# Sums of squares for the q and k norms of the even layer: one fp32 matmul becomes two one-pass matmuls on a rounded part and a rest part

## The chip, the cores and the metric

The kernel runs on one core of one Trainium2 chip. The metric is device time in microseconds (us) of one execution. Engines are named as the profile names them: PE is TensorE's matmul side, PEld its weight loads, DVE is VectorE, ACT is ScalarE, POOL is GpSimd, SP is the engine that issues the DMAs.

## The reference, cut to what matters

The program is one inference step of a two-layer trunk over 640 tokens (128 prompt, 512 sample), with 1024 features. The even layer has one combined input projection; a part of it, `qkv_b`, goes through a short convolution and SiLU, and its q and k heads (4 of each, 128 features per head) are divided by their L2 norm per token before the DeltaNet mixer:

```python
def l2norm(x):
    xf = x.astype(jnp.float32)
    return (xf * lax.rsqrt(jnp.sum(xf * xf, axis=-1, keepdims=True) + EPS)).astype(x.dtype)

# in even_mixer
qa, ka, va, qkv_b, gate_b, ab = jnp.split(h @ w_in, cuts, axis=-1)
qkv_b = jax.nn.silu(dwconv_centred(qkv_b, conv_w))
qb, kb, vb = jnp.split(qkv_b, [B_QK, 2 * B_QK], axis=-1)
qb = l2norm(qb.reshape(bsz, seq, B_HEADS, B_DK))
kb = l2norm(kb.reshape(bsz, seq, B_HEADS, B_DK))
```

## The kernel before

**Tiling.** Activations are kept transposed: features on the 128 partitions, the 640 tokens along the free dimension, processed as two halves of 320 (`HW`). A projection is done in blocks of 128 output features. All large matmuls split each fp32 operand into a part rounded to fp32r (`_hi`) and the rest (`_lo`), and add three products hi·hi, lo·hi, hi·lo; on fp32r operands each product is one record per half in the trace. For block n, ACT writes `w_hi` (`hi(n)`), DVE subtracts it from the raw weights to get `w_lo` (`w_rest(n)`, line L1345, 128x1024), and PE runs `proj(n)` (line L1982: 8 input chunks x 3 products x 2 halves = 48 matmuls). Two slots of weights are used in turn, so `hi(n)` waits until `proj(n - 2)` is done (`proj_done`).

**The even input projection** has blocks 0 to 22. Blocks 0 to 11 make `qkv_b`, block 12 (`E_AB`) the gate columns, blocks 13 to 18 (`E_QA` = 13) q, k and v of the attention, 19 to 22 the output gate. ACT works through the same numbers in its own loop: at step n it waits for `proj(n)`, then does `hi(n + 2)`, then copies block n out of PSUM.

**The L2 norms** are woven into blocks 12 to 17. There are 8 chunks (4 q heads, 4 k heads), two per block:

- ACT squares chunk c into `sq` (`l2_square`, L915). Chunks 0 and 1 at step 12, chunk c + 2 inside `l2_root(c)`.
- PE sums each chunk's squares over the partitions: a matmul with a matrix of ones (`l2_stat`, whose matmul is in `stat`, L2003). It runs directly behind `proj(14)` for chunks 0 and 1, behind `proj(15)` for 2 and 3, behind `proj(16)` for 4 and 5, behind `proj(17)` for 6 and 7. The operands are plain fp32, and the trace has two records for each such matmul.
- ACT takes the inverse root (`l2_root`, Ln at L921 and Exp at L923).
- DVE multiplies chunk c of `qkv_b` by it (L1562). DVE's loop over c has `w_rest(16 + c // 2)` ahead of every even chunk.

**Order.** There is no scheduler. Each engine's program is written out by hand in its own block and runs in the order written; semaphores with fixed counts join the engines. PE's order here is `proj(n)`, the two `l2_stat`, `proj(n + 1)`. The semaphore `norm_sq` counts ACT's squares, `norm_sum` DVE's steps of a norm, `norm_stat` PE's matmuls of a norm. `of(kind, tag, n)` gives the semaphore and its count for step n of a norm.

Of the kernel before, what the change touches and what calls it, by code (L numbers as in the profile page):

```python
# [20 lines left out]
ALU = mybir.AluOpType  # L21
ACT = mybir.ActivationFunctionType
AX_X = mybir.AxisListType.X
F32 = mybir.dt.float32
F32R = mybir.dt.float32r

P = 128
# [4 lines left out]
TW = 640  # L32
HW = TW // 2
# [75 lines left out]
def build(nc, a, outs):  # L109
# [14 lines left out]
    def S(name):  # L124
        if name not in sems:
            sems[name] = stack.enter_context(nc.semaphore(name))
        return sems[name]
# [6 lines left out]
    def of(kind, tag, n):  # L134

        before = NORMS[:[name for name, _, _ in NORMS].index(tag)]
        if kind in ("stat", "ln", "rstd"):

            base = sum(s for name, _, s in before if kind != "stat" or not name.startswith("pre"))
        elif kind == "sq":  # L140
            base = sum(k for _, k, _ in before)
        elif kind == "sum":
            base = sum(k for name, k, s in before if s == 1 and not name.startswith("pre"))
        return S(f"norm_{kind}"), base + n


# [17 lines left out]
    def region(n):  # L164
        o = at[0]
        at[0] += al(n)
        return o

    def place(name, shape, off, dt=F32):
        return nc.alloc_sbuf_tensor_at(name, [P] + shape, dt, offset=BASE + 4 * off)  # L170
# [4 lines left out]
    R_F = region(KD * TW)  # L175
# [8 lines left out]
    R_SCS = region(KD * 32)  # L184
    R_T = region(6 * al(TW))
    R_A = region((NT + 3) * P + 16 + SAMPLE)
    assert BASE + 4 * at[0] <= nc.sbuf_usable_end, (BASE + 4 * at[0], nc.sbuf_usable_end)

    X = place("x_t", [KD, TW], R_X)
# [11 lines left out]
    PA = [[place(f"pre_gain{l}{i}", [16], R_MOD + 192 + 16 * (2 * l + i)) for i in range(2)] for l in range(2)]  # L201
    PG = [[place(f"post_gain{l}{i}", [16], R_MOD + 256 + 16 * (2 * l + i)) for i in range(2)] for l in range(2)]

    EPSC = place("eps", [8], R_EPS)

    def tslot(name, i, shape=None):
# [3 lines left out]
    SQ = [tslot("sq0", 0), tslot("sq1", 1)]  # L210
# [13 lines left out]
    RESH = [place(f"w_out_hi{s}", [KD, P], R_G + 2 * KD * P * s, F32R) for s in range(6)]  # L224
    RESL = [place(f"w_out_lo{s}", [KD, P], R_G + 2 * KD * P * s + KD * P, F32R) for s in range(6)]
    XN = place("x_unit", [KD, TW], R_F)
    YR = [place(f"y_rows{t}", [D], R_H + D * t) for t in range(NT)]

    U = [tslot("u0", 0), tslot("u1", 1)]
# [13 lines left out]
    QKV = place("qkv_b", [12, TW], R_G + 6 * TW)  # L243
# [99 lines left out]
    def bank(b, n=512, p=P):  # L343
        return PS[0:p, b * 512:b * 512 + n]
# [11 lines left out]
    IDENT, ONES = const(C_ID), const(C_ONES)  # L356
# [163 lines left out]
    def tk(g):  # L520

        return slice(HW * g, HW * g + HW)
# [39 lines left out]
    with stack:  # L562
# [192 lines left out]
        def _(act):  # L755
# [143 lines left out]
            for k in range(KD):  # L899
                act.wait_ge(S("h_scaled"), k // 2 + 1)  # L900
                for c, c0, c1 in CONDS:
                    last = act.activation(XN[:, k, c0:c1], XN[:, k, c0:c1], ACT.Identity, bias=MOD[0][:, 2 * k + c:2 * k + c + 1],
                                          scale=PA[0][0][:, 2 * k + c:2 * k + c + 1])
# [7 lines left out]
            def l2_square(c):  # L911
                act.wait_ge(S("e_silu"), 12)
                if c >= 2:
                    act.wait_ge(*of("stat", "l2", c - 1))
                act.activation(SQ[c % 2][:, :], QKV[:, c, :], ACT.Square).then_inc(S("norm_sq"), 1)  # L915

            def l2_root(c):
# [23 lines left out]
            for n in range(23):  # L941
                act.wait_ge(proj_done, n + 1)
                if n + 2 < N0_EVEN_OUT:
                    hi(n + 2)
                b = 2 * (n % 2)
                if n < E_AB:
                    if n >= 2:

                        act.wait_ge(S("e_conv"), 4 * (n - 1))
                        act.wait_ge(S("e_silu"), n - 1)  # L950
                    act.activation(halves(U[n % 2][:, :]), pair(b), ACT.Copy).then_inc(S("e_u"), 1)
                    act.activation(halves(Y[n % 2][:, :]), pair(b), ACT.Copy,
                                   scale=VC[:, V_ECONV + 12 + n:V_ECONV + 13 + n]).then_inc(evac_a, 1)
                elif n == E_AB:
                    act.activation(halves(AB[0:16, :]), pair(b, p=16), ACT.Copy).then_inc(evac_a, 1)
                elif n < E_GATE:
                    act.activation(halves(QA[:, n - E_QA, :]), pair(b), ACT.Copy).then_inc(evac_a, 1)
                else:
                    act.activation(halves(SG[:, n - E_GATE, :]), pair(b), ACT.Silu).then_inc(evac_a, 1)
                if 1 <= n <= 12:  # L960
                    act.wait_ge(S("e_conv"), 4 * n)
                    act.activation(QKV[:, n - 1, :], Y[(n - 1) % 2][:, :], ACT.Silu).then_inc(S("e_silu"), 1)
                if n == E_AB:
                    act.preload_act_table_set("natural_log_exp_and_others")
                    l2_square(0)
                    l2_square(1)
                if n == E_QA:
                    gate_exps()
                if E_QA < n <= E_QA + 4:
                    for c in (2 * (n - E_QA) - 2, 2 * (n - E_QA) - 1):  # L970
                        l2_root(c)
                if n == E_QA + 5:
                    act.wait_ge(S("decay_sums"), 1)
                    act.activation(EB[:, :], GC[:, :], ACT.Exp).then_inc(S("gate_exp"), 1)
                    act.activation(EK[:, :], GT[:, :], ACT.Exp).then_inc(S("gate_exp"), 1)
                if n >= E_GATE:
                    for t in range(2 * (n - E_GATE), min(2 * (n - E_GATE) + 2, NT)):
                        k_rows(t)
# [13 lines left out]
            for r in range(NT):  # L992
# [14 lines left out]
                for c in range(2):  # L1007
                    act.wait_ge(*both("a_ready", c, r + 1))
                    for b in range(2):
                        last = act.activation(DB[c][half(b), :, :], DA[c][half(b), :, half(b)], ACT.Copy)  # L1010
# [12 lines left out]
                for c in range(2):  # L1023
# [3 lines left out]
                    for h in range(4):  # L1027
                        last = act.activation(VB[c][:, h, :], VTOK[:, t, h, :], ACT.Copy, scale=BETA[:, g0 + h:g0 + h + 1])
# [4 lines left out]
                for c in range(2):  # L1033
# [4 lines left out]
                    for b in range(2):  # L1038
                        last = act.activation(RS[c][half(b), :, half(b)], RB[c][half(b), :, :], ACT.Copy)
# [42 lines left out]
            for u, (t, h) in enumerate(ALLU):  # L1082
                s = u % 2
# [247 lines left out]
        def _(dve):  # L1331
# [8 lines left out]
            def w_rest(n, slot=None, k=None):  # L1340

                slot = n % 2 if slot is None else slot
                k = BL[n][1] if k is None else k
                dve.wait_ge(w_hi, n + 1)
                dve.tensor_tensor(WL[slot][:, 0:k, :], RAW[slot][:, 0:k, :], WH[slot][:, 0:k, :].bitcast(F32),  # L1345
                                  ALU.subtract).then_inc(w_lo, 1)
# [191 lines left out]
                taps(y, u, vcol(V_ECONV, c), vcol(V_ECONV + 24, c), "e_conv", 4 * c)  # L1538


            w_rest(E_AB + 2)
            w_rest(E_QA + 2)
            dve.wait_ge(S("ab_turned"), NT)
# [2 lines left out]
            for t in range(NT):  # L1546
                last = dve.tensor_tensor(gates(ZG)[:, t], abv(0)[:, t], DTB[:, :].rearrange("p (d h) -> p d h", d=2), ALU.add)
# [7 lines left out]
            for t in range(NT):  # L1555
                last = dve.tensor_tensor(G[:, 8 * t:8 * t + 8], G[:, 8 * t:8 * t + 8], EAL[:, :], ALU.mult)
            last.then_inc(S("log_decay"), 1)
            for c in range(8):
                if c % 2 == 0:
                    w_rest(E_QA + 3 + c // 2)  # L1560
                dve.wait_ge(*of("rstd", "l2", c + 1))
                dve.scalar_tensor_tensor(QKV[:, c, :], QKV[:, c, :], P ** -0.5 if c < 4 else 1.0,  # L1562
                                         [ACC, RST][c % 2][:, :], ALU.mult, ALU.mult).then_inc(S("l2_done"), 1)
# [75 lines left out]
            for r in range(NT):  # L1639
                n0, t0, e = LEVELS * r, (LEVELS - 1) * r, int(r == 0)  # L1640
                for c in range(2):
# [6 lines left out]
                    if r > 0:  # L1648
                        for h in range(4):
                            q0 = BANK_A[c] * 512 + P * h  # L1650
                            last = dve.scalar_tensor_tensor(ST[c][:, h, :], ST[c][:, h, :], ELC[c][:, h:h + 1],
                                                            PS[:, q0:q0 + P], ALU.mult, ALU.add)
                        last.then_inc(S("state_done"), 1)
                for c in range(2):
# [5 lines left out]
                    for h in range(4):  # L1660
                        last = dve.scalar_tensor_tensor(DA[c][:, h, :], PS[:, BANK_A[x] * 512 + P * h:BANK_A[x] * 512 + P * h + P],
                                                        BETA[:, g0 + h:g0 + h + 1], DQ[c][:, h, :], ALU.mult, ALU.mult)
                    last.then_inc(S("a_ready"), 1)
                dve.wait_ge(*both("a_ready", 1, r + 1))
                for b in range(2):
                    last = dve.tensor_tensor(BS[1][half(b), :, :], DA[1][half(b), :, half(b)],
                                             level_const(LEVELS - 1)[half(b), :, :], ALU.mult)
# [8 lines left out]
                for lv in range(1, LEVELS - 1):  # L1676
                    s = 1 << lv
# [97 lines left out]
            for u, (t, h) in enumerate(ALLU):  # L1775
                s = u % 2
# [198 lines left out]
        def _(pe):  # L1975
# [24 lines left out]
            def stat(sem, src, b=4):  # L2000

                for hf in range(2):
                    last = pe.matmul(bank(b + hf, HW), ONES, src[:, hf * HW:(hf + 1) * HW], start=True, stop=True)  # L2003
                last.then_inc(sem, 1)
# [227 lines left out]
            def l2_stat(c):  # L2232
                if c == 1:
                    pe.wait_ge(S("gate_z"), 1)
                if c >= 2:
                    pe.wait_ge(*of("ln", "l2", c - 1))
                pe.wait_ge(*of("sq", "l2", c + 1))
                stat(S("norm_stat"), SQ[c % 2], 4 + 2 * (c % 2))

            def kv_turn(t):  # L2240
                for kind, sem in ((1, "k_tok"), (2, "v_tok")):
# [105 lines left out]
            for r in range(NT):  # L2347
# [37 lines left out]
                for lv in range(LEVELS - 1):  # L2385
                    n, s = n0 + lv, 1 << lv
# [404 lines left out]
```

## Time and profile before

| | us |
|---|---|
| median of 3 runs | 1910.53 |
| lowest, highest | 1908.95, 1911.67 |
| the profiled execution, device time | 1908.85 |
| span of the profiled execution (first to last instruction) | 1907.1 |
| PE busy | 1817.7 (95%) |
| DVE busy | 979.5 (51%) |
| ACT busy | 825.1 (43%) |

The profiled execution took 1.75 us more than its span, and 1.68 us less than the median of the runs. PE busy time is the union of its records, whose ends are modelled. "PEclk" is TensorE's granted clock, in parts of 2.4 GHz.

### The profile page before, as it was taken

The page shows a single profiled execution, that of the slowest core. Times are in us where ns is not written, and L with a number is a line of the kernel's source. Part 1 is how long each engine was busy: PE and PEld are TensorE (multiplying, and loading weights), DVE is VectorE, ACT ScalarE, POOL GpSimd, SP SyncE. Part 2 cuts the span into 40 slices and gives each one's busy share as a digit, 9 for nine tenths or more (in the row PEclk, how much of TensorE's full clock was granted, in tenths as well). Part 3 has the DMA queues.
Part 4 walks back from the last instruction along what each step waited for, and adds up shares of the span by engine and source line. Part 5 has one row for each costly group of instructions (what it writes and reads, how often), then busy time and mean ns, then how long its engine had stood idle before and what let it go on. Part 6 is the DMA issues. An engine that isn't in the chain of part 4 may idle for free. (4 is left out here: it accounts for less than half of the span.)

```text
span 1907.1 us, 36617 instructions
## 1 busy us (share of the span) xinstructions
PE 1817.7 (95%) x14838; PEld 1675.9 (88%) x14838; DVE 979.5 (51%) x1808; ACT 825.1 (43%) x1420; POOL 55.7 (3%) x57
## 2 busy tenths in 40 slices
PE   5999999898899999999999999999999999999998
PEld 3999866667799999999999887776899999999997
DVE  4443355566746655235556743344366553255555
ACT  4545422225746544124445654343465442244453
POOL 0000122220000000000000000000000000000000
PEclk9999999999999999999999999999999999999999
DMA  7222377651021223222234311111211222122243
GB/s 283 67 62 67 105 230 226 205 181 57 1 71 45 75 68 94 72 66 69 75 97 140 95 44 31 28 32 31 67 45 56 77 81 85 55 77 77 81 135 116
DMA packets 244483, 170.24 MB, mean 89 GB/s; under 512 B 20778, under 2 KB 230924, under 8 KB 243212
## 3 DMA queue, kind: packets, MB, share of 16 engines
q1 hardware_dynamic: 244364, 168.55, 29.7%
q8 instruction: 88, 1.44, 0.3%
q14 instruction: 31, 0.25, 0.0%
HBM read 165.08 MB, written 3.44 MB: 88 GB/s over the span
## 5 line engine op out<-in xcount | busy, mean ns | idle before, releaser
L763 ACT ACTIVATE w_hi<-w_raw 128x1024 fp32r<-128x1024 f32 (+4 forms) x187 | 198.6, 1062 | 542.8 <-PE ps L1982 422.8
L1345 DVE TENSOR_TENSOR w_lo<-w_raw,w_hi 128x1024 fp32r<-128x1024 f32 (+4 forms) x191 | 234.2, 1227 | 361.6 <-ACT w_hi L763 361.2
L1982 PE MATMUL ps<-h_hi,w_hi 128*128 128x320 f32 x1648 | 377.4, 310 | 4.1 <-ACT conv L1171 2.4
L1982 PE MATMUL ps<-h_hi,w_lo 128*128 128x320 f32 x1648 | 375.5, 309 | 0.0
L1982 PE MATMUL ps<-h_lo,w_hi 128*128 128x320 f32 x1648 | 375.3, 309 | 0.0
L1982 PEld LDWEIGHTS ps<-h_hi,w_hi 128*128 128x128 f32 x1648 | 275.5, 188 | 5.7 <-ACT conv L1171 2.9
L1982 PEld LDWEIGHTS ps<-h_lo,w_hi 128*128 128x128 f32 x1648 | 275.6, 188 | 0.0
L1982 PEld LDWEIGHTS ps<-h_hi,w_lo 128*128 128x128 f32 x1648 | 275.4, 188 | 0.0
L2058 PE MATMUL ps<-g_hi,w_hi 128*128 128x320 f32 x352 | 110.0, 313 | 3.5 <-DVE g_lo L1825 2.4
L2058 PE MATMUL ps<-g_lo,w_hi 128*128 128x320 f32 x352 | 108.8, 309 | 0.0
L2058 PE MATMUL ps<-g_hi,w_lo 128*128 128x320 f32 x352 | 108.7, 309 | 0.0
L1351 DVE SCALAR_TENSOR_TENSOR conv<-u,vec_cols,conv 128x511 f32<-128x511 f32 x200 | 101.3, 548 | 13.2 <-ACT conv L1171 11.5
L1355 DVE SCALAR_TENSOR_TENSOR conv<-u,vec_cols,conv 128x511 f32<-128x511 f32 x200 | 100.9, 547 | 0.2 <-DVE conv L1351 0.2
L2058 PE MATMUL ps<-h_hi,w_out_hi 128*128 128x320 f32 x288 | 90.2, 313 | 0.0
L2058 PE MATMUL ps<-h_lo,w_out_hi 128*128 128x320 f32 x288 | 89.0, 309 | 0.0
L2058 PE MATMUL ps<-h_hi,w_out_lo 128*128 128x320 f32 x288 | 89.0, 309 | 0.0
L1176 ACT ACTIVATE g_hi<-gated 128x640 f32 (+1 forms) x44 | 32.6, 741 | 106.3 <-DVE gated L1823 106.3
L2058 PEld LDWEIGHTS ps<-g_hi,w_hi 128*128 128x128 f32 x352 | 66.1, 188 | 4.8 <-DVE g_lo L1825 2.9
L1171 ACT ACTIVATE conv<-ps,vec_cols 128x640 f32<-128x640 f32 x88 | 69.3, 787 | 0.0
L2058 PEld LDWEIGHTS ps<-g_lo,w_hi 128*128 128x128 f32 x352 | 66.1, 188 | 0.2
L2058 PEld LDWEIGHTS ps<-g_hi,w_lo 128*128 128x128 f32 x352 | 66.1, 188 | 0.0
L1843 DVE COPY f_t<-ps 128x640 f32 (+1 forms) x16 | 13.2, 825 | 98.3 <-PE ps L1982 80.5
(355 smaller groups left out, 3299.0 us busy)
## 6 DMA issues: line engine op xcount, KB each, us to landing
w_raw<-in_ffn_w_up SPq DMA_DIRECT2D x88, 512.0 KB, 3.8
w_mod_raw<-in_w_mod SPq DMA_DIRECT2D x80, 512.0 KB, 4.6
w_raw<-in_ffn_w_down SPq DMA_DIRECT2D x48, 704.0 KB, 4.7
w_raw<-in_ev_w_in SPq DMA_DIRECT2D x18, 512.0 KB, 3.8
w_mod_first<-in_w_mod SPq DMA_DIRECT2D x8, 1024.0 KB, 16.1
w_raw<-in_ev_w_out SPq DMA_DIRECT2D x8, 512.0 KB, 4.3
w_raw<-in_od_w_out SPq DMA_DIRECT2D x8, 512.0 KB, 4.3
w_raw<-in_od_w_kv_up SPq DMA_DIRECT2D x24, 128.0 KB, 2.3
```

What stands on the lines that cost most here:

```text
L763: act.activation(WH[slot][:, 0:k, :], RAW[slot][:, 0:k, :], ACT.Copy).then_inc(w_hi, 1)
L1171: act.activation(halves(Y[b][:, :]), pair(b0 + 2 * slot), ACT.Copy, scale=vcol(v0 + b * FCH, j)).then_inc(evac_a, 1)
L1176: act.activation(row(Gh, j), GP[:, :], ACT.Copy).then_inc(S("g_hi_written"), 1)
L1345: dve.tensor_tensor(WL[slot][:, 0:k, :], RAW[slot][:, 0:k, :], WH[slot][:, 0:k, :].bitcast(F32), ALU.subtract).then_inc(w_lo, 1)
L1351: dve.scalar_tensor_tensor(y[:, c0 + 1:c1], u[:, c0:c1 - 1], w_before, y[:, c0 + 1:c1], ALU.mult, ALU.add).then_inc(S(signal), 1)
L1355: dve.scalar_tensor_tensor(y[:, c0:c1 - 1], u[:, c0 + 1:c1], w_after, y[:, c0:c1 - 1], ALU.mult, ALU.add).then_inc(S(signal), 1)
L1843: dve.tensor_copy(halves(row(F, m)), pair(2 * slot)).then_inc(evac_v, 1)
L1982: last = pe.matmul(out, w_of(k, wi), x_of(k, xi, i), start=(k == 0 and p == 0), stop=(k == ks - 1 and p == 2))
L2058: last = pe.matmul(out, w[wi][:, k, :], x[xi][:, k, tk(g)], start=(k == 0 and p == 0), stop=(k == ks - 1 and p == 2))
```

## The change

Each of ACT's squares is written twice: first rounded to fp32r (`l2_sq_hi`), then in full (`sq`). DVE subtracts the one from the other (`l2_rest`, a 128x640 subtraction) into `l2_sq_lo`, in fp32r too. PE waits for that subtraction (`norm_sum`) in place of the square (`norm_sq`), and sums the two parts with two fp32r matmuls per half against a copy of the ones in fp32r, which ACT makes once. The counts of `norm_sum` are moved for the norms that come after. The new buffers lie in a region that is free at that time, the ones in 128 more columns.

```diff
@@ of() @@
         elif kind == "sum":
-            base = sum(k for name, k, s in before if s == 1 and not name.startswith("pre"))
+            base = sum(k for name, k, s in before if name != "on" and not name.startswith("pre"))
...
+    ONESR = place("ones_fp32r", [P], R_ONES, F32R)
...
+    SQH = [place(f"l2_sq_hi{s}", [TW], R_F + TW * s, F32R) for s in range(2)]
+    SQL = [place(f"l2_sq_lo{s}", [TW], R_F + TW * (2 + s), F32R) for s in range(2)]
@@ ACT @@
                 if c >= 2:
                     act.wait_ge(*of("stat", "l2", c - 1))
+                act.activation(SQH[c % 2][:, :], QKV[:, c, :], ACT.Square)
                 act.activation(SQ[c % 2][:, :], QKV[:, c, :], ACT.Square).then_inc(S("norm_sq"), 1)
...
                 if n == E_AB:
                     act.preload_act_table_set("natural_log_exp_and_others")
+                    act.activation(ONESR[:, :], ONES, ACT.Copy)
                     l2_square(0)
                     l2_square(1)
@@ DVE @@
+            def l2_rest(c):
+
+                dve.wait_ge(*of("sq", "l2", c + 1))
+                dve.tensor_tensor(SQL[c % 2][:, :], SQ[c % 2][:, :], SQH[c % 2][:, :].bitcast(F32), ALU.subtract).then_inc(S("norm_sum"), 1)
+
...
             last.then_inc(S("log_decay"), 1)
+            l2_rest(0)
+            l2_rest(1)
             for c in range(8):
                 if c % 2 == 0:
                     w_rest(E_QA + 3 + c // 2)
+                    if c >= 2:
+                        l2_rest(c)
+                        l2_rest(c + 1)
                 dve.wait_ge(*of("rstd", "l2", c + 1))
@@ PE @@
                 if c >= 2:
                     pe.wait_ge(*of("ln", "l2", c - 1))
-                pe.wait_ge(*of("sq", "l2", c + 1))
-                stat(S("norm_stat"), SQ[c % 2], 4 + 2 * (c % 2))
+                pe.wait_ge(*of("sum", "l2", c + 1))
+                for hf in range(2):
+                    out = bank(4 + 2 * (c % 2) + hf, HW)
+                    pe.matmul(out, ONESR[:, :], SQH[c % 2][:, tk(hf)], start=True, stop=False)
+                    last = pe.matmul(out, ONESR[:, :], SQL[c % 2][:, tk(hf)], start=False, stop=True)
+                last.then_inc(S("norm_stat"), 1)
```

On DVE, from the last step of the gates to the scaling of chunk 3, the order before is this (L1345 makes the rest part of a block's weights, of blocks 16 and 17 here; L1562 scales a chunk by its inverse norm):

```order
L1556 TENSOR_TENSOR log_decay<-log_decay,neg_exp_a_log 128x8 x5
L1345 TENSOR_TENSOR w_lo_59<-w_raw_55,w_hi_57 128x1024
L1562 SCALAR_TENSOR_TENSOR qkv_b<-qkv_b,sq_sum 128x640
L1562 SCALAR_TENSOR_TENSOR qkv_b<-qkv_b,rstd 128x640
L1345 TENSOR_TENSOR w_lo_60<-w_raw_56,w_hi_58 128x1024
L1562 SCALAR_TENSOR_TENSOR qkv_b<-qkv_b,sq_sum 128x640
L1562 SCALAR_TENSOR_TENSOR qkv_b<-qkv_b,rstd 128x640
```

The same piece of DVE's order in the changed kernel, where L1351 and L1578 are the two lines above, L1550 is the new subtraction, `sq` the full square, `l_sq_hi` its rounded part and `l_sq_lo` the rest:

```order
L1567 TENSOR_TENSOR log_decay<-log_decay,neg_exp_a_log 128x8 x5
L1550 TENSOR_TENSOR l_sq_lo_110<-sq_75,l_sq_hi_108 128x640
L1550 TENSOR_TENSOR l_sq_lo_111<-sq_76,l_sq_hi_109 128x640
L1351 TENSOR_TENSOR w_lo_59<-w_raw_55,w_hi_57 128x1024
L1578 SCALAR_TENSOR_TENSOR qkv_b<-qkv_b,sq_sum 128x640
L1578 SCALAR_TENSOR_TENSOR qkv_b<-qkv_b,rstd 128x640
L1351 TENSOR_TENSOR w_lo_60<-w_raw_56,w_hi_58 128x1024
L1550 TENSOR_TENSOR l_sq_lo_110<-sq_75,l_sq_hi_108 128x640
L1550 TENSOR_TENSOR l_sq_lo_111<-sq_76,l_sq_hi_109 128x640
L1578 SCALAR_TENSOR_TENSOR qkv_b<-qkv_b,sq_sum 128x640
L1578 SCALAR_TENSOR_TENSOR qkv_b<-qkv_b,rstd 128x640
```

Chunks 0 and 1 are subtracted ahead of the weights of block 16; chunks 2 and 3 behind the weights of block 17 (and so 4 and 5 behind those of block 18, 6 and 7 behind those of block 19).

On PE, at the end of `proj(15)` (L1982) and the start of `proj(16)`, before:

```order
L1982 MATMUL ps<-h_lo,w_hi_58 128x320 x2
L1982 MATMUL ps<-h_hi,w_lo_60 128x320 x2
L2003 MATMUL ps<-sq_74,consts 128x320 x2
L2003 MATMUL ps<-sq_75,consts 128x320 x2
L1982 MATMUL ps<-h_hi,w_hi_57 128x320 x2
L1982 MATMUL ps<-h_lo,w_hi_57 128x320 x2
```

And in the changed kernel, where L1998 is the projection's line:

```order
L1998 MATMUL ps<-h_hi,w_lo_60 128x320 x2
L2256 MATMUL ps<-l_sq_hi_108,ones_fp32r 128x320
L2257 MATMUL ps<-l_sq_lo_110,ones_fp32r 128x320
L2256 MATMUL ps<-l_sq_hi_108,ones_fp32r 128x320
L2257 MATMUL ps<-l_sq_lo_110,ones_fp32r 128x320
L2256 MATMUL ps<-l_sq_hi_109,ones_fp32r 128x320
```

The place of the sums between the projections is the same; there are eight one-pass matmuls for four fp32 ones.

## Rows read from the trace of the kernel before

**Rows 1.** Page, part 1: busy time (us), share of the span, instructions.
```profile
PE 1817.7 (95%) x14838; PEld 1675.9 (88%) x14838; DVE 979.5 (51%) x1808; ACT 825.1 (43%) x1420; POOL 55.7 (3%) x57
```

**Rows 2.** Waits in 130 to 195 us: who waited for whom, us, times, longest.
```profile
DVE w_lo L1345 <- ACT w_hi L763: 34.0, 8, 5.8
ACT w_hi L763 <- PE ps L1982: 28.6, 8, 4.6
```

**Rows 3.** PE timeline behind blocks 14 and 15: start us, us, engine line op.
```profile
154.32 2.31 PE L2003 MATMUL ps<-sq,consts 128*128 128x320 f32 x8
...
163.51 2.31 PE L2003 MATMUL ps<-sq,consts 128*128 128x320 f32 x8
165.42 0.70 PE L1982 MATMUL ps<-h_hi,w_hi 128*128 128x320 f32 x2
165.95 0.45 PE L1982 MATMUL ps<-h_lo,w_hi 128*128 128x320 f32 x2
166.24 0.46 PE L1982 MATMUL ps<-h_hi,w_lo 128*128 128x320 f32 x2
```

**Rows 4.** ACT timeline, the gates and the stage behind block 15.
```profile
143.50 1.37 ACT L915 ACTIVATE sq<-qkv_b 128x640 f32<-128x640 f32 x2
146.96 1.06 ACT L763 ACTIVATE w_hi<-w_raw 128x1024 fp32r<-128x1024 f32 x1 [2.09 <-PE ps L1982]
...
163.79 1.06 ACT L763 ACTIVATE w_hi<-w_raw 128x1024 fp32r<-128x1024 f32 x1 [3.37 <-PE ps L1982]
```

**Rows 5.** DVE timeline, end of the gates to the stage behind block 15.
```profile
152.16 0.47 DVE L1556 TENSOR_TENSOR log_decay<-log_decay,neg_exp_a_log 128x8 f32<-128x8 f32 x5
...
164.88 1.23 DVE L1345 TENSOR_TENSOR w_lo<-w_raw,w_hi 128x1024 fp32r<-128x1024 f32 x1 [4.23 <-ACT w_hi L763]
...
192.44 1.23 DVE L1345 TENSOR_TENSOR w_lo<-w_raw,w_hi 128x1024 fp32r<-128x1024 f32 x1 [4.87 <-ACT w_hi L763]
193.58 0.26 DVE L1567 COPY decay_sum<-ps 128x20 f32<-128x20 f32 x2
```

**Rows 6.** By line, lines L1530 and L906: ns min/median/max.
```profile
L1530 DVE TENSOR_TENSOR h_lo<-x_unit,h_hi x8: 820/825/827, 45.1 to 56.5; 128x640 fp32r<-128x640 f32 x8
L906 ACT ACTIVATE h_hi<-x_unit x8: 737/738/742, 42.7 to 55.7; 128x640 fp32r<-128x640 f32 x8
```

**Rows 7.** Chain of waits and PE timeline near the end: a wait of PE for DVE.
```profile
1814.56 0.04 issue
...
1814.60 0.41 PE L2058 MATMUL ps<-g_hi,w_hi 128*128 128x320 f32 x1 [1.36 <-DVE g_lo L1825]
1814.86 0.31 PE L2058 MATMUL ps<-g_lo,w_hi 128*128 128x320 f32 x1
```

**Rows 8.** PE timeline: three idle times in brackets, in us, of PE.
```profile
237.50 0.95 PE L2195 MATMUL ps<-w_mod_raw,silu_c 128*32 128x256 f32 x8 [2.16 <-DMA w_mod_raw<-in_w_mod]
339.05 0.25 PE L2431 MATMUL ps<-t_blocks,level_z 64*64 64x32 f32 x2 [1.49 <-issue]
1072.21 0.78 PE L2037 MATMUL ps<-f_sq_sum,consts 128*128 128x320 f32 x2 [2.25 <-ACT f_sq L801]
```

**Rows 9.** Windows: us, PE busy (x), PEclk, DMA share, GB/s.
```profile
237.00:238.00 1.00, 0.50 (x8) 0.85 0.66 209
238.00:239.00 1.00, 1.00 (x30) 0.50 0.63 217
...
241.00:242.00 1.00, 1.00 (x17) 0.95 0.79 172
...
1070.00:1072.00 2.00, 0.00 (x0) 1.00 0.16 48
1072.00:1074.00 2.00, 1.78 (x8) 1.00 0.04 8
```

**Rows 10.** Waits of SP's queue, and of PE after 195 us, for DMAs.
```profile
SPq L627 <- PE ps L1982: 29.7, 1, 29.7
...
PE ps L2195 <- DMA w_mod_raw<-in_w_mod: 4.9, 5, 2.2
```

More of the change, by code:

```diff
@@ L186, in build @@
     R_A = region((NT + 3) * P + 16 + SAMPLE)
+    R_ONES = region(P)
     assert BASE + 4 * at[0] <= nc.sbuf_usable_end, (BASE + 4 * at[0], nc.sbuf_usable_end)
```

## The prediction, made before the changed kernel ran

> **What bounds the kernel now.** I read the page's busy times first: PE is busy for 95% of the span, no other engine for more than 51% [rows 1]. So time is won or lost where PE's own chain becomes shorter or longer. Then I read the waits of 130 to 195 us, where the norms lie. PE is in none of the long ones. ACT waits for PE (28.6 us in 8 waits), and DVE waits for ACT (34.0 us in 8 waits) [rows 2]. The order of the chain is the point: PE finishes a block, ACT then rounds the weights of the block after next, DVE then makes their rest part, and PE needs the result only one block later. Here the change makes PE wait for DVE within the same block. Last I read the timelines of PE, ACT and DVE behind one block, and what the granted clock does behind an idle PE.
>
> **The matmuls.** Behind block 15 the sums start at 163.51. The next projection's second pair starts at 165.95, and its pairs follow each other every 0.29 us (165.95, 166.24) [rows 3]. So at full rate the projection begins in effect at 165.95 - 0.29 = 165.66, and the four fp32 matmuls take 2.15 us. One fp32r matmul of the same 128x320 shape takes half a pair, 0.147 us. The eight new ones take 8 x 0.147 = 1.17 us. Each of the four groups thus saves 0.98 us of PE, 3.9 us in all, if nothing waits. There is no row with the new operands; they have the projection's type and shape, so I take its rate, with 0 to 1.2 us per group as bounds.
>
> The Trainium skill bears on this term (FP8 and Floating Point Precision, TensorE Precision Notes): a true fp32 matmul passes the array four times. By that and the row's 0.147 us, a group before would be 16 x 0.147 = 2.35 us and the saving 1.18 us, which would take 0.8 us off the total below. The trace does not quite agree (2.15 us, 3.7 passes' worth), and the row is used.
>
> **ACT.** It gets one copy of 128x128 and eight more squares. A 128x640 write in fp32r takes 0.74 us against 0.72 for the square of before [rows 4, 6]. At step 12 its squares ended at 143.50 + 1.37 = 144.87; with the copy (about 0.25, estimated as a part of a 0.74 us write) and two more squares (at most 1.48) they end by 146.6, ahead of the next work at 146.96 [rows 4]. In the stage behind block 14, two more squares take 1.5 us out of the 3.37 us for which ACT stood idle until 163.79 [rows 4]. ACT costs nothing; without that cover it would cost up to 1.5 us a stage.
>
> **DVE, chunks 0 and 1.** Their subtractions stand behind the last step of the gates (152.16 + 0.47) [rows 5]. A subtraction of 128x640 into fp32r takes 0.825 us [rows 6], and an instruction starts 0.09 us before the record of the one ahead of it ends (192.44 + 1.23 = 193.67 against 193.58) [rows 5]. So they run 152.54 to 153.37 and 153.28 to 154.10. PE comes for them at 154.32 [rows 3]: ready, by 0.2 us. Group one gains 0.98 us.
>
> **DVE, chunks 2 to 7: the new wait.** Chunk 2's square has been ready since before block 15 ended, but its subtraction stands in DVE's order behind the rest part of block 17's weights. That one waits for ACT's rounded part of block 17, and ACT starts it only when `proj(15)` is done, since both use one slot. PE's next instruction behind `proj(15)` waits for the subtraction. Queued behind that waiting instruction are all of `proj(16)` and what follows; ACT's roots and DVE's scaling wait in their turn. Counted from 163.51:
>
> - DVE starts block 17's rest part at 164.88 and ends it at 166.11 [rows 5], so subtraction 2 runs from 166.02 to 166.85 and subtraction 3 from 166.76 to 167.58.
> - PE starts 0.04 us after DVE's end, and its first matmul behind an idle time is followed by the next after 0.26 us in place of 0.147 [rows 7]. Chunk 2's four run from 166.89, with issue slots to 167.59.
> - Chunk 3's four are released at 167.62 and take 0.59 us, to 168.21; with some 0.04 for the short gap, `proj(16)` begins at 168.25.
>
> Before it was 165.66. So the group now costs 2.59 us more. The same happens behind blocks 16 and 17: the same instructions in the same order. Three times 2.59 is 7.77, less 0.98 for group one: **+6.8 us**. Bounds for one of the three: +2.4 (a group's saving at its bound of 1.2 in place of 0.98) to +2.9 (both restarts slow, 0.3 us more), so +6.0 to +7.9 in all.
>
> Nothing later takes this up. After it, PE waits for DMAs for only 4.9 us, at the mod weights; and SP issues the DMAs ahead of those only after waiting 29.7 us for PE's last projection [rows 10]. They move with PE.
>
> **The clock.** PE is now idle from about 163.7 to 166.89, 3.2 us, three times. The trace before has no idle time this long after the start-up. After one of 2.16 us the granted clock was at half (1.2 of 2.4 GHz) for about 3.4 us: 0.85 in 237 to 238, 0.50 in the next three, 0.95 in 241 to 242; after 1.49 us at 339 it fell as well; after 2.25 us at 1072, between dense projections, it stayed at full [rows 8, 9]. So a gap of 3.2 us in dense projections is longer than anything here, and what an idle of over 2 us does went either way. A fall of 3.4 us costs 1.7 us where dense matmuls fill it, less where it starts within the idle time: 1.3 to 1.7, I take 1.65. Of three gaps I take two to bring a fall, the share in which the three rows did: **+3.3 us**. The bounds are 0 and 3 x 1.7 = 5.1.
>
> **The sum.** 6.8 + 3.3 = +10.1 us. On the profiled execution this is 1908.85 + 10.1 = 1918.95. It lies 1.68 us under the median of the runs, so the forecast in the median is 1910.53 + 10.1 = 1920.6.
>
> **The rivals.**
>
> - *The saving alone.* If the subtractions came in time, -3.9 us: 1906.6. Chunks 0 and 1 do. For chunks 2 to 7 this would need DVE to reach the subtraction before ACT has rounded block 17's weights; the written order forbids it. It decides whether DVE's place is ahead of or behind the weights.
> - *Only the wait, no fall of the clock.* +6.8: 1917.3. For it: the 2.25 us at 1072 with the clock at full.
> - *Every gap brings the clock down.* +6.8 + 5.1 = +11.9: 1922.4. For it: 3.2 us is longer than the idle times that brought it down. The Trainium skill speaks for this one (TensorE: Matmul & The Clock Gate, Why this matters for your kernels): a long idle gap between bursts of matmuls sends the array back to the half clock. The trace agrees at 237 us and does not at 1072.
> - *Later waits take up a part.* If the mod weights' DMAs ran by their own time, up to 4.9 us of the delay would vanish: +1.9 to +5.2 by the two sums, 1912.4 to 1915.7. Against it: their queue waits for PE.
> - *The wait is dearer than that*, ACT ending a stage late, so that the next block's rounded weights and with them the subtraction come later still: over +13, 1923.6 and more. ACT's idle 3.37 us speaks against it.
>
> **How the numbers follow.** Chances: forecast (wait, and some falls) 0.55; wait without falls 0.18; all falls full 0.12; the saving alone 0.04; partly taken up 0.06; dearer 0.05. The range reaches from the wait without falls at its lower bound, 1917.3 - 0.8 - 0.8 for the spread of the runs (their lowest lies 1.6 under the median), to the full falls with the upper bound of the wait, 1922.4 + 1.1: 1915.7 to 1923.5, which takes in the first three and leaves out 0.15, or a little more at the edges. A measurement of this kernel can tell about 0.2% (3.8 us) from no change. Faster by more: 0.04. Within it: 0.06. Slower by more: 0.90.
>
> **What the profile after would show.** Eight matmuls at 0.15 us in each group. Behind block 14 no idle time. Behind blocks 15, 16 and 17 an idle time of PE of about 3.2 us each, ended by DVE's subtraction, and a second, tiny one ahead of the second chunk. DVE's subtraction at 0.83 us, right behind the rest part of the weights. Granted clock at half for about 3.4 us behind some of the gaps. The distance from the start of the sums behind block 15 to those behind block 16, 9.19 us before (four stages alike), becomes 11.8, or up to 13.5 with a fall. The prediction is wrong if PE does not wait there, if idle time at the mod weights shrinks, or if the clock never falls.

## The result and the profile after

| | before | changed |
|---|---|---|
| median of 5 runs, us | 1910.47 | 1920.54 |
| lowest, highest | 1905.89, 1911.67 | 1919.15, 1924.02 |
| the profiled execution, device time | 1908.85 | 1920.54 |
| its span | 1907.1 | 1918.7 |

The ratio is 1.0064, with a 95% interval from 1.0052 to 1.0077: 12.2 us slower (9.9 to 14.7). That ratio is not the one of the two medians, which are 10.1 us apart. Its matmuls save 3.9 us of TensorE, as the first experiment shows, and it lost more than twice that.

The page's busy times of the changed kernel, which answer to [rows 1]:

```profile
PE 1820.8 (95%) x14838; PEld 1680.0 (88%) x14838; DVE 984.0 (51%) x1816; ACT 830.9 (43%) x1429; POOL 55.7 (3%) x57
```

They hardly differ from before. DVE has its eight subtractions and ACT its nine writes; PE, which should have been less busy, is 3.1 us busier: 1.2 us of that lie in the stretch of the norms (144.50 against 143.26 us), where 3.9 us of work were saved and part of the rest ran at half clock. Shares of busy time don't show what happened. The waits of 130 to 205 us in the changed kernel do (us in total, times, longest; they answer to [rows 2]):

```profile
DVE w_lo L1351 <- ACT w_hi L767: 33.3, 8, 6.0
ACT w_hi L767 <- PE ps L1998: 26.1, 8, 5.8
...
PE ps L2256 <- DVE l_sq_lo L1550: 9.9, 3, 3.3
```

The third line is new: PE waits three times for DVE's subtraction, 3.3 us each. PE's timeline behind block 14, then behind blocks 15 and 16 (start us, us, engine line op, in brackets the idle time ahead; they answer to [rows 3]):

```profile
153.38 0.30 PE L2256 MATMUL ps<-l_sq_hi,ones_fp32r 128*128 128x320 f32 x1
153.52 0.31 PE L2257 MATMUL ps<-l_sq_lo,ones_fp32r 128*128 128x320 f32 x1
...
154.54 0.46 PE L1998 MATMUL ps<-h_hi,w_hi 128*128 128x320 f32 x2
...
165.06 0.60 PE L2256 MATMUL ps<-l_sq_hi,ones_fp32r 128*128 128x320 f32 x1 [3.31 <-DVE l_sq_lo L1550]
165.46 0.47 PE L2257 MATMUL ps<-l_sq_lo,ones_fp32r 128*128 128x320 f32 x1
...
179.59 0.39 PE L2256 MATMUL ps<-l_sq_hi,ones_fp32r 128*128 128x320 f32 x1 [3.31 <-DVE l_sq_lo L1550]
179.82 0.31 PE L2257 MATMUL ps<-l_sq_lo,ones_fp32r 128*128 128x320 f32 x1
...
180.33 0.39 PE L2256 MATMUL ps<-l_sq_hi,ones_fp32r 128*128 128x320 f32 x1
...
180.99 0.45 PE L1998 MATMUL ps<-h_hi,w_hi 128*128 128x320 f32 x2
```

The first group is what the change wanted: eight matmuls from 153.38 to 154.54, 1.16 us, with no wait. In the others PE stands still for 3.31 us first. The records behind the wait at 165.06 are 0.27 us apart (0.47 us long), those behind the one at 179.59 mostly 0.15 us apart: the former ran at half clock.

DVE's timeline in the same stage shows what PE waited for (it answers to [rows 5]):

```profile
151.62 1.55 DVE L1550 TENSOR_TENSOR l_sq_lo<-sq,l_sq_hi 128x640 fp32r<-128x640 f32 x2
...
162.95 1.23 DVE L1351 TENSOR_TENSOR w_lo<-w_raw,w_hi 128x1024 fp32r<-128x1024 f32 x1 [2.62 <-ACT w_hi L767]
164.09 1.55 DVE L1550 TENSOR_TENSOR l_sq_lo<-sq,l_sq_hi 128x640 fp32r<-128x640 f32 x2
...
178.63 1.55 DVE L1550 TENSOR_TENSOR l_sq_lo<-sq,l_sq_hi 128x640 fp32r<-128x640 f32 x2
```

And ACT's, where L920 writes the full squares of chunks 2 and 3 and L767 rounds the weights of block 17:

```profile
157.30 0.72 ACT L920 ACTIVATE sq<-qkv_b 128x640 f32<-128x640 f32 x1
...
160.01 0.72 ACT L920 ACTIVATE sq<-qkv_b 128x640 f32<-128x640 f32 x1
161.87 1.06 ACT L767 ACTIVATE w_hi<-w_raw 128x1024 fp32r<-128x1024 f32 x1 [1.14 <-PE ps L1998]
```

DVE stood idle for 2.62 us until 162.95, although chunk 2's square was ready from 158.02 and chunk 3's from 160.73, because the weights' rest part stood first in its order and waited for ACT. ACT's rounding of the weights waited for the block that PE had just finished.

The granted clock around the first wait, in windows of 1 us (us, PE busy (x), PEclk, DMA share, GB/s; they answer to [rows 9]):

```profile
163.00:164.00 1.00, 0.00 (x0) 1.00 0.00 0
164.00:165.00 1.00, 0.00 (x0) 0.70 0.00 0
165.00:166.00 1.00, 0.94 (x4) 0.50 0.52 105
...
170.00:171.00 1.00, 1.00 (x5) 0.50 0.00 0
171.00:172.00 1.00, 1.00 (x7) 0.89 0.00 0
```

The clock was at half (1.2 of 2.4 GHz) from about 164.4 to 171.1, some 6.8 us, and again for 3.4 us from 191.7. Behind the wait that ended at 179.59 it stayed at full.

**Where the 11.6 us of span went.** I cut each trace at matmuls that all kernels have. In this table a stretch is the difference of two record starts, in us:

| stretch, from and to | before | changed |
|---|---|---|
| to the first projection matmul | 46.09 | 45.16 |
| the norms' stretch: first projection matmul to the first matmul on the decays | 144.98 | 156.16 |
| to the first matmul of the DeltaNet stage | 34.18 | 34.18 |
| DeltaNet and attention, to a wait of the first FFN (640.80 before) | 415.55 | 414.66 |
| from there to 1072.21 before | 431.41 | 431.43 |
| to 1152.49 | 80.28 | 81.39 |
| to 1461.42 | 308.93 | 310.47 |
| to 1898.67 | 437.25 | 436.88 |

The norms' stretch has +11.18 us of the +11.66 at the last cut. Most of what differs beside it goes with falls of the granted clock that came in one execution and not in the other: the 1.1 us by 1082 and the 1.5 us by 1164 are two such falls in the changed kernel's trace, and DeltaNet and attention has one fall there against two before. The start differs without that: it takes 44.23 to 46.09 us in the traces of all kernels here. These few us by chance are a part of the scatter of the runs, and the reason why the experiments below are read by this stretch as well as by their medians. They are not all of it: of the runs of the kernel before, one with a mean granted clock of 0.998 took 1912.11 us and one with 0.992, on the same chip, 1910.02.

PE's waits for the mod weights in the changed kernel, behind 195 us (us in total, times, longest; it answers to [rows 10], where they are 4.9 us):

```profile
PE ps L2211 <- DMA w_mod_raw<-in_w_mod: 5.6, 5, 2.8
```

### The profile page after: what moved, and what is told of

Its sections match the earlier page's. It is cut to its first block and busy times, and to the rows that moved or that the text cites. A ratio compares the mean times of both kernels' runs of the same rounds, so it can differ in the third digit from the quotient of the medians.

```text
span 1918.7 us, 36634 instructions
## 1 busy us (share of the span) xinstructions
PE 1820.8 (95%) x14838; PEld 1680.0 (88%) x14838; DVE 984.0 (51%) x1816; ACT 830.9 (43%) x1429; POOL 55.7 (3%) x57
## 5 line engine op out<-in xcount | busy, mean ns | idle before, releaser
L767 ACT ACTIVATE w_hi<-w_raw 128x1024 fp32r<-128x1024 f32 (+4 forms) x187 | 198.5, 1061 | 543.4 <-PE ps L1998 421.9
L1351 DVE TENSOR_TENSOR w_lo<-w_raw,w_hi 128x1024 fp32r<-128x1024 f32 (+4 forms) x191 | 234.1, 1227 | 362.9 <-ACT w_hi L767 362.4
L1998 PE MATMUL ps<-h_hi,w_hi 128*128 128x320 f32 x1648 | 377.4, 310 | 4.1 <-ACT conv L1177 2.4
L1998 PE MATMUL ps<-h_lo,w_hi 128*128 128x320 f32 x1648 | 376.4, 310 | 0.0
L1998 PE MATMUL ps<-h_hi,w_lo 128*128 128x320 f32 x1648 | 376.2, 310 | 0.0
L1998 PEld LDWEIGHTS ps<-h_hi,w_hi 128*128 128x128 f32 x1648 | 276.4, 188 | 5.0 <-ACT conv L1177 2.9
L1998 PEld LDWEIGHTS ps<-h_lo,w_hi 128*128 128x128 f32 x1648 | 276.4, 188 | 0.0
L1998 PEld LDWEIGHTS ps<-h_hi,w_lo 128*128 128x128 f32 x1648 | 276.4, 188 | 0.0
L1357 DVE SCALAR_TENSOR_TENSOR conv<-u,vec_cols,conv 128x511 f32<-128x511 f32 x200 | 101.2, 548 | 13.3 <-ACT conv L1177 11.6
```

The lines of the kernel that those rows point to most:

```text
L767: act.activation(WH[slot][:, 0:k, :], RAW[slot][:, 0:k, :], ACT.Copy).then_inc(w_hi, 1)
L1357: dve.scalar_tensor_tensor(y[:, c0 + 1:c1], u[:, c0:c1 - 1], w_before, y[:, c0 + 1:c1], ALU.mult, ALU.add).then_inc(S(signal), 1)
L1998: last = pe.matmul(out, w_of(k, wi), x_of(k, xi, i), start=(k == 0 and p == 0), stop=(k == ks - 1 and p == 2))
```

## The experiments

All were timed against the kernel before on the same chip. "Stretch" is the norms' stretch of the table above, in each kernel's own trace.

### The subtraction ahead of the weights

```diff
                 if c % 2 == 0:
                     w_rest(E_QA + 3 + c // 2)
-                    if c >= 2:
-                        l2_rest(c)
-                        l2_rest(c + 1)
                 dve.wait_ge(*of("rstd", "l2", c + 1))
                 dve.scalar_tensor_tensor(QKV[:, c, :], QKV[:, c, :], P ** -0.5 if c < 4 else 1.0,
                                          [ACC, RST][c % 2][:, :], ALU.mult, ALU.mult).then_inc(S("l2_done"), 1)
+                if c + 2 < 8:
+                    l2_rest(c + 2)
```

> Edit to the changed kernel: DVE's subtraction of chunk c + 2 stands right behind the scaling of chunk c, ahead of the next block's weights, in place of behind them. Theory (the place of the subtraction in DVE's order makes PE wait): PE's three idle times of 3.31 us go, each of the four groups keeps its saving of 0.98 us, so 3.9 us less than the kernel before: 1906.6 us where the kernel before has 1910.5, and no granted clock at half between 150 and 200 us. Rival (the new work itself costs: eight more squares on ACT, six more subtractions beside them, the pairs of matmuls): still 7 to 10 us more than before, 1917 to 1921 us.

Measured: 1901.55 us (median of 12) against 1908.15 (25), ratio 0.9965 [0.9952, 0.9977]. The stretch was 141.08 us, 3.90 less than before, and this is the theory's number. Its PE timeline has no wait there, the granted clock stays at full from 150 to 200 us, and DVE's subtractions lie in idle time of DVE (the first two lines are DVE, the others PE):

```profile
158.03 0.82 DVE L1550 TENSOR_TENSOR l_sq_lo<-sq,l_sq_hi 128x640 fp32r<-128x640 f32 x1 [0.43 <-ACT sq L920]
160.73 0.83 DVE L1550 TENSOR_TENSOR l_sq_lo<-sq,l_sq_hi 128x640 fp32r<-128x640 f32 x1 [0.43 <-ACT sq L920]
```

```profile
161.57 0.31 PE L2255 MATMUL ps<-l_sq_hi,ones_fp32r 128*128 128x320 f32 x1
...
169.78 0.31 PE L2255 MATMUL ps<-l_sq_hi,ones_fp32r 128*128 128x320 f32 x1
```

From one group to the next it is 8.21 us now, 9.19 before [rows 3]: 0.98 us saved per block. With the same work on every engine and only six instructions of DVE in another place, the loss became a gain. The median, however, was 6.6 us under before, more than the 3.9 expected (by the ratio 6.7, from 4.4 to 9.2); that is taken up at the end.

### The wait without the new matmuls

```diff
                 pe.wait_ge(*of("sum", "l2", c + 1))
-                for hf in range(2):
-                    out = bank(4 + 2 * (c % 2) + hf, HW)
-                    pe.matmul(out, ONESR[:, :], SQH[c % 2][:, tk(hf)], start=True, stop=False)
-                    last = pe.matmul(out, ONESR[:, :], SQL[c % 2][:, tk(hf)], start=False, stop=True)
-                last.then_inc(S("norm_stat"), 1)
+                stat(S("norm_stat"), SQ[c % 2], 4 + 2 * (c % 2))
```

> Edit to the changed kernel: PE still waits for DVE's subtraction, but then sums the full squares with the old fp32 matmuls; the subtraction's result is not used. Theory (the wait costs, not the matmuls): behind blocks 15 to 17 the first sum starts 3.47 us after the projection as in the changed kernel, two chunks of 1.07 us follow, and 2.15 us of before are taken off: +3.5 us for each of three, +10.4 us, and 0 to 5 us for the clock, about +13.7 us: 1924 us (1920.9 to 1926). Rival (the one-pass pairs are what is slow): near the kernel before, 1910 to 1914 us.

Measured: 1923.71 us (5) against 1908.15, ratio 1.0072 [1.0051, 1.0094]. PE waited as before, with the old matmuls behind:

```profile
165.12 4.08 PE L2019 MATMUL ps<-sq,consts 128*128 128x320 f32 x8 [3.31 <-DVE l_sq_lo L1550]
179.54 4.61 PE L2019 MATMUL ps<-sq,consts 128*128 128x320 f32 x8 [3.31 <-DVE l_sq_lo L1550]
195.24 3.97 PE L2019 MATMUL ps<-sq,consts 128*128 128x320 f32 x8 [3.31 <-DVE l_sq_lo L1550]
```

The eight records took 2.31 us at full clock [rows 3] and about 4 us here, at half. The loss needs no new matmul, only the wait.

### The new work without the wait

```diff
                 if c >= 2:
                     act.wait_ge(*of("stat", "l2", c - 1))
+                    act.wait_ge(*of("sum", "l2", c - 1))
                 act.activation(SQH[c % 2][:, :], QKV[:, c, :], ACT.Square)
...
-                pe.wait_ge(*of("sum", "l2", c + 1))
+                pe.wait_ge(*of("sq", "l2", c + 1))
```

with the old matmuls in place of the new ones, as in the experiment above.

> Edit to the changed kernel: all of ACT's and DVE's new work stays (ones, rounded squares, subtractions in the changed places), but PE waits for the full square only and sums it with the old fp32 matmuls, as before the change. ACT waits for the subtraction of chunk c before it overwrites its rounded square, which has long been done. Theory (ACT's and DVE's additions are hidden): as the kernel before, 1910.5 us within 1.5, with no idle time of PE between 150 and 200 us. Rival (the additions cost by themselves): 3 us or more above before.

Measured: 1908.84 us (12) against 1908.15, ratio 0.9997 [0.9984, 1.0010]; the stretch was 144.97 us against 144.98, and PE had no idle time in it. Nine more writes of ACT and eight more subtractions of DVE cost nothing.

### The gap filled with matmuls

```diff
                 if E_QA < n <= E_QA + 4:
+                    if n > E_QA + 1:
+                        pe.wait_ge(*evacuated(n - 1))
+                        keep_busy(2 * ((n + 1) % 2), 7)
                     for c in (2 * (n - E_QA) - 2, 2 * (n - E_QA) - 1):
                         l2_stat(c)
```

> Edit to the changed kernel: ahead of the sums behind blocks 15, 16 and 17 PE runs seven fp32 matmuls of 256 columns on constants, about 0.45 us each, 3.1 us of the 3.31 in which it would be idle; their result is overwritten. The wait for DVE stays as it is. Theory (a third of the loss is the granted clock that falls behind the idle time): the wait alone is left, 3 x 2.7 - 1.0 = +7.2 us: 1917.7 us, with the clock at full between 150 and 200 us in every run. Rival (the clock has no part in it and the wait itself costs all of the 10 us): 1920.5 us.

The added `pe.wait_ge` is for the bank that the filling matmuls overwrite; they start at 161.48, right behind the projection, so it costs nothing there.

Measured: 1917.57 us (8) against 1908.15, ratio 1.0046 [1.0031, 1.0061]. The stretch was 152.18 us, 7.20 over before. Behind the filling matmuls the wait for DVE is 0.29 us, the sums start as late as in the changed kernel, and the clock stays at full (PE timeline, then windows):

```profile
161.48 3.18 PE L2197 MATMUL ps<-consts 128*128 128x256 f32 x14
164.96 0.39 PE L2256 MATMUL ps<-l_sq_hi,ones_fp32r 128*128 128x320 f32 x1 [0.29 <-DVE l_sq_lo L1550]
```

```profile
160.00:165.00 5.00, 4.71 (x27) 1.00 0.00 0
165.00:170.00 5.00, 5.00 (x33) 1.00 0.39 108
```

So of the changed kernel's +11.18 us in the stretch, 7.20 are the wait less the saving, and 3.98 the clock. The whole run did not show that split yet: 1917.57 is near the 1917.7 expected, but before was at 1908.15 on that chip, so it was 9.4 us over it.

### The changed kernel, a gap of 2 us and the filled gap, side by side

The changed kernel ran again, unaltered:

> The changed kernel, unaltered, beside the two below on one chip, so that the share of the clock is a difference between kernels of one call. Theory: 10 us above the kernel before, and in its trace three idle times of 3.31 us of PE, with the granted clock at half behind two of them, or one or three, as the gaps happen to fall. The rival without the clock: +7.2 us.

The filled gap with 3 matmuls in place of 7:

```diff
-                        keep_busy(2 * ((n + 1) % 2), 7)
+                        keep_busy(2 * ((n + 1) % 2), 3)
```

> As the changed kernel with the gap filled, but with three matmuls ahead of the sums in place of seven, so that PE is idle for about 2.0 us behind blocks 15 to 17 in place of 3.31. The trace before has an idle time of 2.25 us between dense projections with the clock at full. Theory (only the longer gap brings the clock down in this stage): no half clock between 150 and 205 us, +7.2 us over the kernel before, as with the gap filled. Rival (any gap of over 2 us in dense work does it as well): some half clock there, and a time nearer to the changed kernel's, +10 us.

And the filled gap once more:

> The kernel with the filled gap (seven matmuls) once more, beside the changed kernel. Theory: 3 us under the changed kernel of this call (2 to 5), since only the granted clock behind the gaps is taken away; +7.2 us over the kernel before. Rival (the clock has no part): the same time as the changed kernel within 1 us.

| kernel | median us (runs) | ratio to before | idle of PE, x3 | us at half clock | stretch |
|---|---|---|---|---|---|
| before | 1909.51 (11) | | none | 0 | 144.98 |
| changed | 1917.89 (5) | 1.0050 [1.0035, 1.0064] | 3.31 | 3.4, 3.4, 3.4 | 156.19 |
| 3 matmuls | 1916.30 (5) | 1.0040 [1.0026, 1.0054] | 2.02 | 0, 3.4, 3.4 | 155.18 |
| 7 matmuls | 1917.94 (6) | 1.0052 [1.0034, 1.0071] | 0.29 | 0, 0, 0 | 152.18 |

(The stretch of before is that of its one trace.) Two expectations fell, that of the gap of 2 us and that of the filled gap. The gap of 2.02 us brought the clock down behind two of three waits; in the PE timeline and the windows of this kernel:

```profile
176.69 0.38 PE L2256 MATMUL ps<-l_sq_hi,ones_fp32r 128*128 128x320 f32 x1 [2.02 <-DVE l_sq_lo L1550]
```

```profile
177.00:178.00 1.00, 1.00 (x6) 0.63 0.91 242
178.00:179.00 1.00, 1.00 (x6) 0.50 0.89 268
```

Being under 2.25 us is no protection, then. Nor is the gap of 2.25 us at 1072, with the clock at full in the trace before [rows 8, 9], a sign of safety. The same wait in the changed kernel's first trace was followed by a fall:

```profile
1081.59 0.78 PE L2053 MATMUL ps<-f_sq_sum,consts 128*128 128x320 f32 x2 [2.25 <-ACT f_sq L805]
```

```profile
1083.00:1084.00 1.00, 1.00 (x6) 0.50 0.31 41
```

It was so in five of the fourteen traces of all kernels here. And the medians of the changed and the filled kernel were equal, although their stretches differ by 4.01 us. The filled kernel's six runs reach from 1913.32 to 1923.63, so I ran the pair again.

### The pair again, with the early subtraction

> The changed kernel again, beside the filled gap and the early subtraction on one chip. In the traces so far the stretch of the norms (first projection matmul to the first matmul on the decays) takes 144.98 us before, 156.2 in the changed kernel and 152.18 with the gap filled, so 11.2 and 7.2 us more; but the medians of whole runs of the last call show no difference between changed and filled. Theory (the granted clock costs some 4 us in that stretch, and the rest of the kernel scatters by as much): changed +8 to +12 us over the kernel before, and 2 to 4 us over the filled one.

> The filled gap (seven matmuls) again. Theory: the stretch of the norms takes 152.18 us, and the whole +7.2 us over the kernel before, 2 to 4 us under the changed kernel. Rival (what the clock costs in the stretch comes back later): the whole is as in the changed kernel, though the stretch is 3 to 4 us shorter.

> The early subtraction again. Theory: the stretch of the norms takes 144.98 - 3.9 = 141.08 us, and the whole is 3.9 us under the kernel before; the 6.6 us of the first call hold 2 to 3 us of scatter. Rival (the gain is larger than the matmuls' saving): 6 us or more under it again.

Before was at 1911.41 us (11). The changed kernel was at 1920.22 (6 runs), ratio 1.0059 [1.0042, 1.0076], stretch 156.76 with three falls of 3.4 us. The filled gap was at 1917.79 (6), ratio 1.0041 [1.0028, 1.0053], stretch 152.19: 2.4 us under the changed kernel, where 2 to 4 were expected. The two comparisons give 0 and 2.4 us; that the clock costs 4 us in the stretch is shown, that all of it arrives at the end of the run is not.

The early subtraction was at 1901.26 (6), ratio 0.9957 [0.9941, 0.9973], stretch 141.09. That is 10.2 us under before with 3.9 us in the stretch, and my account fell short here, as in the first comparison. By the ratio it is 8.2 us (5.2 to 11.3).

### Is there a gain beyond the norms?

The early subtraction with its gain given back ahead of the DeltaNet stage:

```diff
                 if n == E_QA + 5:
+                    pe.wait_ge(*evacuated(n - 1))
+                    keep_busy(2 * ((n + 1) % 2), 9)
                     pe.wait_ge(*of("ln", "l2", 8))
```

> The kernel with the early subtraction, and nine fp32 matmuls of 256 columns on constants (some 3.85 us) behind block 18, whose result is overwritten: the time saved in the norms is given back ahead of the DeltaNet stage, which so starts as late as in the kernel before. The early subtraction has been 6.6 and 10.2 us under before in two calls, its stretch of the norms only 3.9. Theory (the 3.9 us are all that it gains; what is beyond is scatter of the later stages): as the kernel before within 2 us. Rival (something beyond the norms gains by it as well, wherever the later stages start): 3 us or more under before.

and the early subtraction as it was:

> The early subtraction a third time, for its distance to before and to the padded one on one chip, and for a third trace. Theory: 3.9 us under both, with scatter of 2 us. Rival (a gain beyond the norms): 6 to 10 us under before again, and in a trace of a run of 1901 us the DeltaNet stage shorter than 415 us or without a half clock.

| kernel | median us (runs) | ratio to before | stretch | DeltaNet and attention |
|---|---|---|---|---|
| before | 1909.79 (23) | | 144.98 | 415.55 |
| padded | 1908.53 (12) | 0.9998 [0.9985, 1.0010] | 144.95 | 411.58 |
| early subtraction | 1905.30 (12) | 0.9975 [0.9962, 0.9987] | 141.09 | 416.41 |

The padded kernel is as before: what is beyond the norms does not gain by the change itself. The early subtraction is, by the ratio, 4.8 us under before (2.5 to 7.3), which holds the 3.9; by the medians it is 3.2 us under the padded kernel, from which it differs by the padding alone. The three comparisons gave 0.9965, 0.9957 and 0.9975. All are gains; only the last interval holds 3.9 us (0.9980), so 6.7, 8.2 and 4.8 us were seen where 3.9 are explained. The padded kernel's trace shows how large chance is: no fall of the clock in DeltaNet and attention, 411.58 us for it, against two falls and 415.55 in the trace of before. Why two comparisons of three fell on the low side stays open. The kept traces can't tell: those of the early subtraction are of runs at 1906.36, 1907.11 and 1905.05 us, with 416.71, 415.54 and 416.41 us for DeltaNet and attention, as long as before or longer, and none is of a run near 1901.

## Why the prediction was right, and where it was off

- **The forecast**, 1920.6 us, met the measured 1920.54, and the likeliest case came true: the wait, and the clock at half behind two of three gaps. That it met to a tenth is luck, as the ratio of the same runs makes it 12.2 us, and the two later comparisons had the changed kernel 8.4 and 8.8 us over before.
- **The matmuls**: 0.98 us per group was forecast. The early subtraction measured 3.90 us for four. Here the rule of the Trainium skill (FP8 and Floating Point Precision, TensorE Precision Notes), four passes for a true fp32 matmul, would have given an estimate of 1.18 per group and 4.7 for four; the stretch speaks for the trace's rate.
- **ACT hidden, DVE's first group in time**: yes. The ones took 0.31 us where 0.25 was estimated, the first group had no wait, and the kernel with the new work but no wait ran as before. ACT still waited for PE ahead of each rounding (1.14 us at 161.87), so the rival of a dearer wait is out too.
- **The wait**: 3.31 us was measured for "about 3.2", three times, in the place and by the order that was named. The step was mis-sized by a little: a group cost 2.73 us more than before, not 2.59 (with the gap filled, from one group to the next 11.92 us against 9.19). The term that was off is PE's start 0.04 us after DVE's end, from [rows 7]; it accounts for 0.10 of the 0.14. Here DVE's subtraction ended at 178.63 + 0.82 = 179.45 and PE started at 179.59, 0.14 later, and 0.15 for the second chunk. The wait less the saving is +7.20 us, against +6.8. The bounds of this term were drawn too tight: three times 2.9 less 0.98 is 7.7, not 7.9, and neither takes in the case without any saving, which the bounds of the matmuls allowed and which would have been about +10.7.
- **Nothing later takes it up**: the stretches behind the norms were the same but for the chance differences above. PE's waits for the mod weights did not shrink, as the line under the table shows. The rival that these DMAs absorb the delay is out.
- **The clock**: +3.3 was forecast, with two falls of 3.4 us and 1.65 each. In the stretch it was 3.98 us, from one time of 6.8 us at half and one of 3.4. So the share of gaps was right, and the size of one was not: the clock can stay down for twice the time that the rows before showed. So the distance from the sums behind block 15 to those behind block 16 was 14.53 us, over the 13.5 that was allowed for it; the next one, without a fall, was 11.91 against 11.8. "1.3 to 1.7 us a fall" held for single ones: three cost 4.01 us together.
- **The rivals**: the saving alone would have been 1906.6 us, and in the stretch that saving is what came when DVE's order was changed (-3.90 us). "Every gap brings the clock down" occurred in two later traces of the same kernel. In the three traces of the changed kernel eight of nine gaps of 3.31 us did it, and all three of the kernel with the wait and the old matmuls. The rule of the Trainium skill that a long idle gap between bursts of matmuls sends the array back to the half clock (TensorE: Matmul & The Clock Gate, Why this matters for your kernels) agrees with these eleven and not with the one that ended at 179.59.

## What to carry to other kernels

When a matmul is made cheaper by a step on another engine, ask where that step stands in that engine's order, not how long it is: 0.8 us of work behind an instruction that waits for PE's own last result cost PE 3.3 us. Put such a step right behind the work that readies its input. Where the gap can't be avoided, count the granted clock behind it as a cost of its own: here 1.3 to 1.5 us for a time of 3.4 us at half, and by difference some 2.6 us for the one of 6.8.

## What was not expected of the hardware

- PE was at half clock for 6.8 us without a break behind one idle time of 3.31 us (changed kernel, 164.4 to 171.1), though it worked from 165.06 on. The trace of before had only single times of 3.4 us. It was no single case: the kernel with the wait and the old matmuls had 6.8 us around the wait that ended at 179.54, and the one with the new work and no wait 10.2 us from 448 us on.
- An idle time of 2.02 us between dense projections brought the clock down twice in three. The wait of 2.25 us (the one at 1072.21 in the trace before) was followed by a fall in five of the fourteen traces, one of 1.83 us at 1152.49 in six of the fourteen, and those of 3.31 us in eleven of twelve. The length of the gap alone did not decide it: the same gap, with the same work around it, went either way.
- PE started its sums 0.14 to 0.15 us after DVE's subtraction had ended, and a projection at 1814.60 in the trace before 0.04 us after [rows 7].
- The same stretch of dense work repeated to 0.02 and 0.04 us between kernels and executions (34.17 to 34.19, 431.41 to 431.45), so that a trace cut at fixed matmuls tells 0.1 us where medians of runs tell 2.
